# Wide block-diagonal products in the levels of a chunked recurrence

**Profile.** How to read it: one execution, slowest core, us unless ns; L and a number is a source line. 1 busy time by engine, 2 the same in 40 slices (tenths; PEclk the granted TensorE clock), 3 DMA queues, 4 the chain that set the end, 5 groups by cost and what they waited for, 6 DMA issues and landing times. The chain is left out here.

```text
span 5170.2 us, 103090 instructions
## 1 busy us (share of the span) xinstructions
PE 4385.8 (85%) x43314; PEld 3340.7 (65%) x43314; DVE 2558.8 (49%) x4264; ACT 1496.5 (29%) x2639; POOL 1122.0 (22%) x834
## 2 busy tenths in 40 slices
PE   5899799877988699869995998599688869968798
PEld 3778588855657577658884666487444558854356
DVE  3465344456657447534445666400565651035666
ACT  1232322224540123322223551100344411014441
POOL 2233133211102223223321111322021112210301
PEclk8999899999999799989998999799899989989999
DMA  5645423242234555423323134333311432341124
GB/s 202 200 171 203 121 53 77 74 183 54 62 90 161 157 180 207 168 81 77 77 53 119 45 86 154 132 96 98 109 35 41 127 138 90 95 128 46 28 53 171
DMA packets 534911, 574.12 MB, mean 111 GB/s; under 512 B 138580, under 2 KB 438356, under 8 KB 531332
## 3 DMA queue, kind: packets, MB, share of 16 engines
q1 hardware_dynamic: 406852, 488.68, 30.0%
q10 hardware_dynamic: 127616, 78.95, 5.2%
HBM read 369.54 MB, written 202.19 MB: 111 GB/s over the span
## 5 line engine op out<-in xcount | busy, mean ns | idle before, releaser
L1109 PE MATMUL pr_acc<-hH,pr_wh 128*128 128x512 f32 (+1 forms) x2184 | 830.6, 380 | 44.2 <-issue 43.9
L1110 PE MATMUL pr_acc<-hL,pr_wh 128*128 128x512 f32 (+1 forms) x2184 | 811.4, 372 | 0.0
L1111 PE MATMUL pr_acc<-hH,pr_wl 128*128 128x512 f32 (+1 forms) x2184 | 810.8, 371 | 0.0
L1109 PEld LDWEIGHTS pr_acc<-hH,pr_wh 128*128 128x128 f32 x2184 | 413.7, 189 | 140.5 <-issue 67.2
L1153 POOL TENSOR_TENSOR pr_wl<-pr_w,pr_wh 128x1024 fp32r<-128x1024 f32 x118 | 280.1, 2374 | 975.4 <-DVE pr_wh L1173 975.4
L1110 PEld LDWEIGHTS pr_acc<-hL,pr_wh 128*128 128x128 f32 x2184 | 413.6, 189 | 73.8 <-issue 0.8
L1111 PEld LDWEIGHTS pr_acc<-hH,pr_wl 128*128 128x128 f32 x2184 | 412.7, 189 | 74.2
L2167 ACT ACTIVATE an_p<-an_p,an_stat 128x1280 f32<-128x1280 f32 (+5 forms) x372 | 339.5, 913 | 277.8 <-DVE an_stat L2243 274.2
L1173 DVE CAST pr_wh<-pr_w 128x1024 fp32r<-128x1024 f32 x118 | 82.9, 702 | 639.9 <-PE pr_acc L1111 615.9
L1143 ACT COPY pr_out<-pr_acc 128x1024 f32<-128x1024 f32 (+2 forms) x118 | 123.9, 1050 | 833.5 <-PE pr_acc L1111 833.5
L2239 DVE CUSTOM_DVE_ANT_0 an_p<-an_s,an_mask 128x256 f32<-128x256 f32 (+8 forms) x308 | 275.0, 893 | 176.8 <-PE an_s L2110 81.3
(11 more groups left out here) (315 smaller groups left out, 8422.3 us busy)
## 6 DMA issues: line engine op xcount, KB each, us to landing
pr_w<-in_w_in ACTq DMA_DIRECT2D x108, 512.0 KB, 4.1
CHK<-ri_out SPq DMA_DIRECT2D x24, 1920.0 KB, 8.0
rk_in<-CHK SPq DMA_DIRECT2D x120, 384.0 KB, 5.3
UT<-pr_out SPq DMA_DIRECT2D x45, 640.0 KB, 4.4
U<-pr_out SPq DMA_DIRECT2D x50, 512.0 KB, 4.2
mod_w<-in_w_mod SPq DMA_DIRECT2D x16, 1536.0 KB, 13.2
mo_w<-in_w_out SPq DMA_DIRECT2D x16, 1024.0 KB, 9.8
BIAS<-wb_bias SPq DMA_DIRECT2D x8, 1600.0 KB, 6.9
```

The source lines that it names most:

```text
L1109: nc.tensor.matmul(out, wh[:, u, k, 0:m], hi, start=(k == 0), stop=False)
L1110: nc.tensor.matmul(out, wh[:, u, k, 0:m], lo, start=False, stop=False)
L1111: ins = nc.tensor.matmul(out, wl[:, u, k, 0:m], hi, start=False, stop=(k == KT - 1))
```

**Old kernel.**

| what | value |
|---|---|
| median time | 5167.39 us |
| profiled execution, its own time | 5171.96 us |
| span of that execution | 5170.2 us |
| mean granted clock of TensorE | 0.933 |
| TensorE busy, whole span | 4385.8 us (85%) |
| VectorE / ScalarE / GpSimd busy | 2558.8 / 1496.5 / 1122.0 us |
| from 855 to 907 us (in the recurrence) | TensorE 47.48, VectorE 25.44, ScalarE 12.66 of 52 us |
| from 907 to 959 us | TensorE 46.12, VectorE 23.77, ScalarE 13.34 of 52 us |

**Task.**

```
S_t   = diag(decay_t) S_{t-1} - (erased along k_t) + k_t v_t^T      # state, 64 x 64 per head
U     = (I + L)^-1                # L: strict triangle of the chunk's 64 x 64 gram
out   = q . (local part through U)  +  (q through U) . S_in
```

**Patch.** The transposes U are also kept as block-diagonal 128 x 128 matrices UB (one chunk in each corner, zeros elsewhere), and the level's W as WB. start_t, level_d and solve each make one product of full height in place of two half ones. VectorE fills UB from TU at the start of a block and subtracts the level's result once into TU and in two half-partition pieces into UB; ScalarE writes W into Ws and in two pieces into WB. The order of the levels becomes d(n), w(n+2), running over the pairs without a break between levels. The turned transposes of the odd pair go to banks 0 and 1.

```diff
                 def start_t(b, u, g):
-                    pe.wait_ge(tu.sem, tu.nth(NP * b + g + 1))
+                    pe.wait_ge(ubs.sem, ubs.nth(NP * b + g + 1))
                     for q in range(4):
-                        for c in range(2):
-                            ins = nc.tensor.matmul(wbank(u, g)[half[c], q * CH:(q + 1) * CH], TU[half[c], u, g, q, 1, :],
-                                                   pair[half[c], :], start=True, stop=True)
+                        ins = nc.tensor.matmul(wbank(u, g)[:, q * CH:(q + 1) * CH], UB[:, g, q, :], pair[:], start=True, stop=True)
...
                     for q in range(4):
                         if lv < NLEV - 1:
-                            for c in range(2):
-                                nc.tensor.matmul(o[half[c], q, 0, :], TU[half[c], u, g, q, 1, :], Ws[half[c], g, q, :],
-                                                 start=True, stop=True)
-                        for c in range(2):
-                            ins = nc.tensor.matmul(o[half[c], q, 1, :], Ws[half[c], g, q, :], TU[half[c], u, g, q, 1, :],
-                                                   start=True, stop=True)
+                            nc.tensor.matmul(o[:, q, 0, :], UB[:, g, q, :], Ws[:, g, q, :], start=True, stop=True)
+                        ins = nc.tensor.matmul(o[:, q, 1, :], WB[:, g, q, :], TU[:, u, g, q, 1, :], start=True, stop=True)
...
-                        for c in range(2):
-                            ins = nc.tensor.matmul(wbank(u, k)[half[c], q * P:(q + 1) * P], TU[half[c], u, g, q, 1, :],
-                                                   X[half[c], g, q, :], start=True, stop=True)
+                        ins = nc.tensor.matmul(wbank(u, k)[:, q * P:(q + 1) * P], UB[:, g, q, :], X[:, g, q, :], start=True, stop=True)
...
-                    for lv in range(1, NLEV):
-                        level_w(b, u, lv, 0)
-                        level_w(b, u, lv, 1)
-                        level_d(b, u, lv, 0)
-                        level_w(b, u, lv, 2)
-                        level_d(b, u, lv, 1)
-                        level_d(b, u, lv, 2)
...
+                    for n in range(ND):
+                        level_d(b, u, n)
+                        if n + 2 < ND:
+                            level_w(b, u, n + 2)
+                        else:
+                            solve(b, u, n + 2 - ND)
...
+                def level(b, u, n):            # ScalarE
+                    g, k = n % NP, NP + n
+                    act.wait_ge(pw.sem, pw.nth(NW * b + k + 1))
+                    w = wbank(u, k)[:, 0:256].rearrange("p (q k) -> p q k", k=CH)
+                    if n < ND - NP:
+                        nc.scalar.copy(Ws[:, g, :, :], w)
+                    for c in range(2):
+                        ins = nc.scalar.copy(square(WB, g, c), w[half[c]])
+                    ins.then_inc(aw.sem, 1)
...
-                    nc.vector.tensor_tensor(o, o, dbank(n).rearrange("p (q a k) -> p q a k", q=4, a=2)[:, :, both, :],
-                                            ALU.subtract).then_inc(dl.sem, 1)
+                    more = dbank(n).rearrange("p (q a k) -> p q a k", q=4, a=2)
+                    if lv < NLEV - 1:
+                        nc.vector.tensor_tensor(TU[:, u, g, :, :, :], TU[:, u, g, :, :, :], more, ALU.subtract)
+                    for c in range(2):
+                        o = square(UB, g, c)
+                        ins = nc.vector.tensor_tensor(o, o, more[half[c], :, 1, :], ALU.subtract)
+                    ins.then_inc(dl.sem, 1)
+
+                def widened(b, u, g):
+                    dve.wait_ge(tu.sem, tu.nth(NP * b + g + 1))
+                    for c in range(2):
+                        ins = nc.vector.tensor_copy(square(UB, g, c), TU[half[c], u, g, :, 1, :])
+                    ins.then_inc(ubs.sem, 1)
```

More of the change, by code:

```diff
@@ L1232, in rwkv_core @@
     pq, dq = core.counter("rk_qmn"), core.counter("rk_qmn_out", lead=2 * NP)
-    dgp = core.counter("rk_diag")
+    dgp, ubs = core.counter("rk_diag"), core.counter("rk_u_wide")
     pn, py = core.counter("rk_next"), core.counter("rk_y")
@@ L1243, in rwkv_core @@
         Ws = core.sb(s, "rk_ws", [P, NP, 4, CH])
+        UB = core.sb(s, "rk_ub", [P, NP, 4, P])
+        WB = core.sb(s, "rk_wb", [P, NP, 4, P])
         X = core.sb(s, "rk_x", [P, NP, 4, P])
@@ L1264, in dbank, with tbank, square @@
             return bank[4 + (n + 1) % 2]
+        def tbank(g, i):
+            return bank[(6 if g % 2 else 0) + i]
+        def square(x, g, c):
+            return x[half[c], g, :, half[c]]
         def qbank(g, c):
@@ L1351, in turned @@
                         pe.wait_ge(v_in.on(u), v_in.step(b, u))
+                        pe.wait_ge(dg.sem, dg.nth(2 * NP * (b + 1)))
+                    elif g == 1:
                         pe.wait_ge(dq.sem, dq.nth(NP * b))
@@ L1354, in turned @@
                         pe.wait_ge(dy.sem, dy.nth(2 * b - 2))
-                    pe.wait_ge(atx.sem, atx.nth(2 * (NP * b + g)))
-                    pe.wait_ge(dbk.sem, dbk.nth(NP * b + g))
+                    else:
+                        pe.wait_ge(atx.sem, atx.nth(2 * (NP * b + g - 1)))
+                        pe.wait_ge(dbk.sem, dbk.nth(NP * b + g - 1))
                     for j, src in enumerate((D[:, u, g, 0, A_KT, :], D[:, u, g, 1, A_KT, :], VI[:, u, 0, g, :], VI[:, u, 1, g, :])):
-                        ins = nc.tensor.transpose(bank[6][:, j * P:(j + 1) * P], src, ident[:])
+                        ins = nc.tensor.transpose(tbank(g, 0)[:, j * P:(j + 1) * P], src, ident[:])
                     ins.then_inc(ptx.sem, 1)
                     for j in range(4):
-                        ins = nc.tensor.transpose(bank[7][:, j * P:(j + 1) * P], D[:, u, g, j % 2, A_BE + j // 2, :], ident[:])
+                        ins = nc.tensor.transpose(tbank(g, 1)[:, j * P:(j + 1) * P], D[:, u, g, j % 2, A_BE + j // 2, :], ident[:])
                     ins.then_inc(ptx.sem, 1)
                 def start_t(b, u, g):
-                    pe.wait_ge(tu.sem, tu.nth(NP * b + g + 1))
+                    pe.wait_ge(ubs.sem, ubs.nth(NP * b + g + 1))
                     pe.wait_ge(aw.sem, aw.nth(NW * b + g - 1))
                     for q in range(4):
-                        for c in range(2):
-                            ins = nc.tensor.matmul(wbank(u, g)[half[c], q * CH:(q + 1) * CH], TU[half[c], u, g, q, 1, :],
-                                                   pair[half[c], :], start=True, stop=True)
+                        ins = nc.tensor.matmul(wbank(u, g)[:, q * CH:(q + 1) * CH], UB[:, g, q, :], pair[:], start=True, stop=True)
                     ins.then_inc(pw.sem, 1)
@@ L1382, in bv, with level_w @@
                     ins.then_inc(pb.sem, 1)
-                def level_w(b, u, lv, g):
-                    k = NP + (lv - 1) * NP + g
+                def level_w(b, u, n):
+                    lv, g, k = n // NP + 1, n % NP, NP + n
                     if lv == 1:
                         pe.wait_ge(ml.sem, ml.nth(NP * b + g + 1))
+                        pe.wait_ge(aw.sem, aw.nth(NW * b + g + 1))
                     else:
-                        pe.wait_ge(dl.sem, dl.nth(ND * b + (lv - 2) * NP + g + 1))
+                        pe.wait_ge(dl.sem, dl.nth(ND * b + n - NP + 1))
                     pe.wait_ge(aw.sem, aw.nth(NW * b + k - 1))
@@ L1396, in level_w, with level_d @@
                     ins.then_inc(pw.sem, 1)
-                def level_d(b, u, lv, g):
-                    k, n = NP + (lv - 1) * NP + g, (lv - 1) * NP + g
-                    pe.wait_ge(aw.sem, aw.nth(NW * b + k + 1))
+                def level_d(b, u, n):
+                    lv, g = n // NP + 1, n % NP
+                    pe.wait_ge(aw.sem, aw.nth(NW * b + NP + n + 1))
                     if n < 2:
-                        pe.wait_ge(ab.sem, ab.nth(NP * b + NP))
+                        pe.wait_ge(ab.sem, ab.nth(NP * b + n + 2))
                     else:
@@ L1494, in block_of @@
                     bv(b, u, 1)
+                    level_w(b, u, 0)
+                    level_w(b, u, 1)
                     bv(b, u, 2)
-                    for lv in range(1, NLEV):
-                        level_w(b, u, lv, 0)
-                        level_w(b, u, lv, 1)
-                        level_d(b, u, lv, 0)
-                        level_w(b, u, lv, 2)
-                        level_d(b, u, lv, 1)
-                        level_d(b, u, lv, 2)
-                        first = isinstance(b, int) and b == 0
-                        if lv == 1 and not first:
+                    for n in range(ND):
+                        level_d(b, u, n)
+                        if n + 2 < ND:
+                            level_w(b, u, n + 2)
+                        else:
+                            solve(b, u, n + 2 - ND)
+                        if n == 1:
                             pe.wait_ge(atx.sem, atx.nth(2 * (NP * b + NP)))
```

(28 more changed lines are left out.)

**After the run.** The kernel now needs 6.8% more time.

The changed kernel takes 5524.53 us (median of 4 runs, 5502.04 to 5537.94) against 5171.84 us for the kernel before in the same measurements: 1.0683 times as long, 95% interval 1.0658 to 1.0707. The profiled execution has a span of 5500.2 us where that of before had 5170.2, 330 us more.

What follows compares the result with a forecast made beforehand. TensorE, busy nine tenths of the recurrence, was taken to bound it: +11 us for products less 4 to 5 gives about +6.5 us a block, +130 us in 20 blocks, less some hidden by waits: 5285 us, range 5190 to 5370.

Steps and rivals of the forecast that it cites:

- The price of a product: level_d and start_t: a full-height product about 104 ns, 208 ns for both chunks against 117 ns; 120 pairs a block, +11 us.
- 2.1 us for the turn: A pair's turn on TensorE: 16 x 0.104 + 16 x 0.029 us, in which VectorE's 1.53 us and ScalarE's 1.1 us fit.
- The gain of 4 us from the new order: Recurrence: the pipelined order was given 4 us a block of the about 8 us of waits.
- the block's 8 us of idle time: Of a block's 45.5 us some 37 are filled with records; about 8 are waits between levels and at the block's ends.
- A stall of VectorE of 1 us or less: Recurrence: VectorE, its step grown from 0.69 to 1.53 us, only just fits and stalls TensorE by 1 us or less a block.
- the +6.5 us a block: Recurrence: sum of +11 us for products, less 4 to 5; +130 us in 20 blocks, less some hidden by waits.
- Solve, priced as even: Solve: with 128 columns, its cost stays about even.

**Why the direction was right and the size wrong.**

The forecast was 5285 us, +130 us in the recurrence's 20 blocks less a little that waits would hide; the kernel took 353 us more than before. The main cause of the slowdown is what was forecast: one full-height product costs more than the two half products that it replaces. With level_d alone put back to half products, all copies kept, the kernel fell from 1.0683 to 1.0272 times the time before, 212 us. With each of level_d's wide products instead split into two of 128 rows by 64 stationary columns it took 5321 us in one run, some 200 us less than the change: it is the 128 stationary columns that cost, not the full height and not the copies. The second cause was not priced: start_t waits for the wide copy of the inverses' transposes. With start_t alone put back to half products, without that wait, the kernel took 1.0435 times the time before, 128 us less than with the change.

In what follows, the start of a block goes from its first transposes to its first level_w, the levels from there to its first solve, and the tail from there to the next block. A turn of a pair is one level_w and one level_d.

**The price of a product: right, a little low.** From another stage's eight records in 1.00 us I took 0.104 us a record, 208 ns for both chunks, against 117 ns. The row beside it, with 1.10 us for the same eight, gives 0.118. In level_d it was 0.112, so 224 ns. Over 108 products a block that is +11.6 us for the +9.7 that my price gives. Putting level_d back to half products took 11.5 us out of a block, 11.1 of them in the levels.

**Switches between shapes: left out.** Level_w stayed at 64 x 64, so TensorE changes shape twice in a pair's turn. I had 2.1 us for the turn; it takes 2.54, of which 0.26 are those two switches and 0.13 the dearer records. The Trainium skill (TensorEngine Tiling (Array Packing), Key Properties) says that changing the tiling mode drains TensorE; the trace agrees, at 0.21 us between the last full record and the first half one instead of 0.11, and 0.15 instead of 0.03 the other way. In 15 turns that is 3.9 us a block. With the 11.6 us of the products it would be 15.5 us, but with the order alone changed the levels and the tail took 37.8 us, with the whole change 50.1, only 12.3 more. Where the other 3 us went was not isolated.

**The gain of 4 us from the new order: in the wrong place.** I took the block's 8 us of idle time for waits between levels and at the ends of a block, and let the order remove half. In one block of the kernel before, the levels and the tail are (stretch and its us; busy us of TensorE, its weight loads, VectorE, ScalarE and GpSimd; granted clock; share and GB/s of the DMA engines):

```profile
833.57:860.13 26.56, 26.54 (x871) 25.73 (x869) 15.19 (x24) 6.07 (x17) 10.85 (x12) 1.00 0.19 49
860.13:871.86 11.73, 7.57 (x342) 7.12 (x339) 4.68 (x13) 1.79 (x3) 2.96 (x5) 0.98 0.01 3
```

TensorE is busy 26.54 of the 26.56 us of the levels and idle 4.2 of the 11.7 us behind them. Gaps shorter than a record's 0.22 us do not show as idle time, so this alone does not say that the levels had nothing to give. The order by itself, with all products narrow, does: the levels took 28.2 us for 28.4. It gave 2.8 us a block, all but about 0.2 of it outside the levels, 35 us for the kernel. That is less than the 4 us, but not by enough to explain the miss.

**A stall of VectorE of 1 us or less: the step that failed.** I looked for it in the levels, where the change has none: TensorE's turn of 2.54 us hides VectorE's 1.53. It arose at the start of a block, where I had given start_t's wait for the wide copy no price at all. VectorE fills the wide matrix of one pair, then copies that pair's transposes, and so on; the third pair's fill stands behind a copy that waits for TensorE, which itself has start_t to do first. The timeline of the changed kernel:

```profile
1022.96 0.60 PE L1375 MATMUL rk_ps<-ident,rk_in 128*128 128x128 f32 x4
...
1023.60 0.69 DVE L1647 COPY rk_bk<-rk_ps 128x512 f32<-128x512 f32 x1 [2.08 <-PE rk_ps L1375]
1024.32 0.59 DVE L1615 COPY rk_ub<-rk_tu 64x256 f32<-64x256 f32 x2
1024.97 1.10 PE L1382 MATMUL rk_ps<-rk_pair,rk_ub 128*128 128x64 f32 x8 [1.40 <-DVE rk_ub L1615]
```

TensorE's transposes, VectorE's copy, VectorE's fill and then start_t follow one after the other, and TensorE is idle 1.40 us in front of the last (1.32 and 0.46 us for the first two pairs of that block). Over all 20 blocks start_t waited 59.1 us for VectorE, 3.0 us a block. The start of a block went from 7.2 to 12.6 us where I had given it +1 us (12 products at 0.09). With start_t put back it took 6.0 us, and with the three fills merely put first 9.8 us.

**The clock.** The same start of a block took 10.48 us at a granted clock of 1.00 and 13.81 us at 0.69 in the changed kernel:

```profile
892.66:906.47 13.81, 10.61 (x85) 9.27 (x82) 5.68 (x13) 3.43 (x10) 2.07 (x4) 0.69 0.85 202
...
956.14:966.62 10.48, 7.37 (x86) 6.46 (x82) 5.30 (x13) 3.43 (x10) 2.07 (x4) 1.00 0.81 193
```

TensorE's idle time is 3.1 to 3.2 us in both; the 3.3 us between them are its own work, part of it at the lower of the two levels. The kernel before has this too: a start of 8.77 us at 0.67, in a block that comes after a tail with 3.4 us of idle time. Over the first layer's recurrence the granted clock was 0.96 before, 0.94 with the change, 0.97 with the fills put first and 0.99 with start_t narrow, where those waits are gone. So part of what the waits cost is paid through the clock. An estimate from these stretches: at 1.00 the start took 10.5 us with the change and 5.75 us with start_t narrow, 4.7 us more, of which 3.1 are waits and 1.6 the wide products and their switches; on average it was 12.6 against 6.0, 6.6 us more, so about 1.9 us a block came with the lower clock.

**The sum.** By the runs: the order -35 us, level_d wide +212, start_t wide with its wait +128, together 305 of the 353 us. In the profiled executions the same three are -2.8, +11.5 and +7.3 us a block, 16.0 of the 16.1 us that the change adds, so within this sum no further cause of size is left in the recurrence. The two ways of adding differ by some 20 us a step; why was not isolated. Against the +6.5 us a block that I forecast, the start brought 5.5 us that I had not counted (6.6 against the order alone, for 1.1), the levels 2.6 (12.3 for 9.7), and the order gave 1 to 2 us less. The extra copies were hidden under the wide products; with level_d narrow they show, at 1.2 us a block in the levels (29.4 against 28.2 us). Solve, priced as even, was even: its eight wide records take 1.11 us, and the tail of a block is 9.6 us with the change, a wide level_d in it, as with all products narrow.

**What to carry to other kernels.**

Two small products in different corners of the array run side by side; one block-diagonal product that halves the instructions does the same work with a stationary matrix twice as wide, and is paid by those columns. Split into the two halves of its output columns, it cost hardly more than the corners did, but the kernel, at 5321 us, still lost to the one before through its copies and waits. Take the price of a product from the spacing of records of the same shape, find in which stretch the idle time lies before giving it to a new order, and for every new copy ask who waits for it at the start of the loop and what stands in front of it in its engine's queue. Keep the narrow original readable for the first consumer, so that only later ones wait for the copy.

**What the runs showed of the hardware.**

Spacing of float32 records at full clock, by stationary and moving columns: 64 and 64, in two tiles side by side, 0.029 us (0.058 us in one tile); 64 and 128, 0.055 us in two tiles (0.109 in one); 128 and 64, 0.112 us; 128 and 128, 0.112 us too, once the first record of a group is past. A tile here is the part of the array that one record uses. The 64 and 128 come from solve in the kernel before, 32 records in the 1.74 us up to the next group:

```profile
860.13 1.92 PE L1422 MATMUL rk_ps<-rk_x,rk_tu 64*64 64x128 f32 x32
861.87 0.34 PE L1442 MATMUL rk_ps<-rk_g,rk_tx 64*64 64x64 f32 x8
```

One tile costs about what the larger of the two numbers of columns does, and with 64 stationary columns it costs the same with 64 or 128 rows. In the changed kernel, the moving columns halved from solve (the second line) to the last level_d (the first) save nothing that can be seen:

```profile
1067.45 1.10 PE L1422 MATMUL rk_ps<-rk_tu,rk_wb 128*128 128x64 f32 x8
1068.40 1.11 PE L1430 MATMUL rk_ps<-rk_x,rk_ub 128*128 128x128 f32 x8
```

The Trainium skill (TensorE: Matmul & The Clock Gate, LDWEIGHTS (loading the stationary operand)) says that the load of the stationary matrix goes by its columns and not by its rows, P / 1.2 ns; that is 107 ns for 128 columns, and the trace agrees with 0.112 us a record.

Two tiles of the same 128 rows but different column halves overlap as fully as two corners do: 29 ns a record in both. The weight loads of that run keep the same pace, each group of four starting 0.12 us after the last and lying over the running matmuls:

```profile
1031.40 0.20 PEld L1422 LDWEIGHTS rk_ps<-rk_ws,rk_ub 128*64 128x64 f32 x4
1031.52 0.20 PEld L1424 LDWEIGHTS rk_ps<-rk_tu,rk_wb 128*64 128x64 f32 x4
```

The same page of the Trainium skill (What overlaps and what doesn't, under The mechanism) says that a load overlaps a running matmul only when the row group differs; here the measurement says otherwise, and it decides.
